# Layer 1's output stage: the order of TensorE's blocks around the value product and the probability turns

## The chip, the cores and the metric

The kernel runs on one core of one Trainium2 chip. The metric is the device time of one launch in microseconds (us). Before the change it is 2760.17 us, the median of 3 runs (2758.69 to 2760.25).

## The reference, cut to what matters

One inference step of a decoder trunk with two layers, for 2048 prompt tokens (16 tiles of 128) and 8 sample tokens. Layer 0 mixes by a gated short convolution, layer 1 by three groups of dilated window attention; beside either stands an attention over 256 memory rows. What the change touches is the end of layer 1, for the prompt:

```python
def dil_layer(x, dil_fn, mem_kv, norm_g, w_in, q_norm_g, mem_q_g, w_out):
    ...
    dil_out = dil_fn(qd).reshape(b, t, D_DIL) * jax.nn.silu(gd)
    q = rms_norm(mq.reshape(b, t, MEM_HEADS, HEAD_DIM), mem_q_g) * (HEAD_DIM ** -0.5)
    mem_out = mem_attend(q, mem_kv).reshape(b, t, D_MEM) * jax.nn.silu(mg)
    out = jnp.concatenate([dil_out, mem_out], axis=-1) @ w_out
    return x + out

def mem_attend(q, mem_kv):
    s = jnp.einsum('bthe,bmhe->bhtm', q, mem_kv[:, :, 0], preferred_element_type=jnp.float32)
    p = jax.nn.softmax(s, axis=-1)
    return jnp.einsum('bhtm,bmhe->bthe', p, mem_kv[:, :, 1].astype(jnp.float32)).astype(q.dtype)
```

`dil_out` is the sum of the three groups' outputs, weighted by their softmax denominators (`combine_groups`). Projections are done in a split form: each operand is a high and a low part, and three products (high by high, high by low, low by high) are summed.

## The kernel before, in words

The engines run programs written out by hand, in order, and meet at counting semaphores; no scheduler orders anything. `out_stage` (line 3085) is called twice, with `conv` true for layer 0 and false for layer 1. It goes over the 16 tiles t = 0 to 15: `first()` for tile 0, then `step(t)` for t = 1 to 15, then a tail. The eight banks of PSUM have fixed roles: bank 0 takes every turn (transpose) of queries, of the mixed rows and of the gated output; banks 1 and 2 the scores; banks 3 and 4 the turned probabilities, with the value product's sums in bank 3 too; bank 6 the left half of the output projection, bank 7 the right half.

The blocks of TensorE (PE) in `step(t)`, by the names used below, with their lines in the kernel before:

- values(t-1), L3652: 8 products of probabilities by memory values. It waits until ScalarE (ACT) and VectorE (DVE) have copied the turned probabilities (`probs_first` L3277, `probs_second` L3546).
- query turn, `turn_query(t)`, L3635 reading `front`: 4 turns into bank 0. It waits for the query's load, for `olo_done` of tile t-2, and for `mlo_done` of tile t-1 (L3757), that is until bank 0's earlier contents have been read.
- right end, `right_end(t-2)`: the last 4 chunks of the right half of tile t-2, 12 products of 128x512 (L129, L130, L131).
- scores(t): 12 products of 128x256, from the turned query's two parts, which ACT (L3350) and DVE (L3520) make.
- output turns, `turn_o(t-1)`, L3635 reading `front_og`: 4 turns into bank 0. They wait for the gate, DVE's L3459, which reads the value product's sums.
- left(t-1): 24 products of 128x512. The second 12 wait for `low_o`, DVE's L3466.
- gather (tiles 4 to 11): sample rows' values, L2674, two instructions, 4 records.
- probability turns, `turn_probs(t)`, L3690: 8 turns.
- mix turns, `turn_mix(t)`, L3635 reading `front_od`: 4 turns into bank 0, of the weighted sum of the groups, which DVE ends with L3447.
- right begin, `right_begin(t-1)`: the first 4 chunks of the right half of tile t-1, 12 products of 128x512.
- `dec_end(t)`: small work on the 8 sample tokens for some t; in layer 1 it is 3 turns at t = 1, 2 at t = 2, 2 at t = 3, 8 of 8x8 at t = 12 (L2682), and two projections of 16 products at t = 13 and 14 (L2694, L2695). `dec.project` waits at t = 13 for DVE's `og_low`, and at t = 14 for DVE's `dec.add(0)` (L2822).

DVE's and ACT's orders matter too. After the mix turns of tile t ACT does `mix_high(t)` (L3329, bank 0 to the high part), behind `probs_first(t)` (L3277). DVE does `mix_low(t)` (L3532, bank 0 less the high part), behind `probs_second(t)`; it is what counts `mlo_done`. Then comes DVE's own `dec_end(t)`: the joins of sample values, `og_low` at t = 13, the two adds from t = 14 on. At the start of the next step DVE does `query_low` (L3520), the gate (L3459), `add_right` (L3478) and the maxima of the scores (L3524), in this order.

Of the kernel before, what the change touches and what calls it, by code (L numbers as in the profile page):

```python
# [3084 lines left out]
def out_stage(core, block, layer, src, x, y, ops_in, x_s, y_s, keys, front=None, remains=None, follow=None, closing=None):  # L3085
# [13 lines left out]
    conv = layer == 0  # L3099
# [11 lines left out]
    def pair_at(t):  # L3111

        return [2 * (t - PAIR0), 2 * (t - PAIR0) + 1] if 0 <= t - PAIR0 < PAIRS else []
    with ExitStack() as st:
# [516 lines left out]
        def _(pe):  # L3631
            def turn(rows):

                for h in range(H):
                    t = pe.transpose(ps[:, 0, h * HD:(h + 1) * HD], rows[:, h * HD:(h + 1) * HD], ident[:, :])  # L3635
                return t

            def project(u, half, chunks):

                for k in chunks:  # L3640
                    m = split3(pe, ps[:, 6 + half, :], cat(0, u)[:, k, :], cat(1, u)[:, k, :],
                               *ops_in.wo(k, half), k == 0, k == KO - 1)
                return m

            def values(t):

                pe.wait_ge(first_done, t + 1)
                pe.wait_ge(second_done, t + 1)
                for h in range(H):
                    for mt in range(MT):  # L3650
                        p, of = pt[:, h * MT + mt, :], v[:, mt, h, :]
                        m = pe.matmul(sums[:, h, :], of if conv else p, p if conv else of, start=(mt == 0),  # L3652
                                      stop=(mt == MT - 1))
                m.then_inc(summed, 1)

            def right_end(t):

                project(t % 2, 1, range(MIX, KO)).then_inc(right_done, 1)

            def turn_o(t):  # L3660

                pe.wait_ge(og_done, t + 1)
                turn(og).then_inc(oturned, 1)

            def left(t):
                if t:
                    pe.wait_ge(mlo_done, t + 1)
                    pe.wait_ge(left_added, t)
                    project(t % 2, 0, range(MIX))
                pe.wait_ge(olo_done, t + 1)  # L3670
                project(t % 2, 0, range(MIX, KO)).then_inc(left_done, 1)

            def right_begin(t):
                pe.wait_ge(right_added, t)
                project(t % 2, 1, range(MIX))

            def scores(t):
                pe.wait_ge(qlo_done, t + 1)
                for h in range(H):
                    at = (h % 2) * MEM  # L3680
                    m = split3(pe, ps[:, 1 + h // 2, at:at + MEM], qt_hi[:, h, :], qt_lo[:, h, :],
                               kt_hi[:, h, :], kt_lo[:, h, :], True, True)
                m.then_inc(scored, 1)

            def turn_probs(t):
                pe.wait_ge(evened if conv else exped, t + 1)
                for h in range(H):
                    for mt in range(MT):
                        at = ((h * MT + mt) % 4) * P
                        m = pe.transpose(ps[:, 3 + h // 2, at:at + P], prob[:, h, mt * P:(mt + 1) * P], ident[:, :])  # L3690
                m.then_inc(pturned, 1)

            def turn_mix(t):
                pe.wait_ge(ops, (t + 1) * COPS)
                turn(od).then_inc(mturned, 1)

            def dec_soft(t):

                if t == SOFT0:
                    pe.wait_ge(dec.exped, 1)  # L3700
                if t == SOFT0 + 1:
                    pe.wait_ge(dec.p_copied, 1)
                if not conv and t == SOFT0 + 2:
                    pe.wait_ge(dec.exped, 2)
                if not conv and t == SOFT0 + 3:
                    pe.wait_ge(dec.p_copied, 2)

            def dec_middle(t):
                for v in pair_at(t - 1):
                    dec.gather(pe, v)  # L3710

            def dec_end(t):
                if conv and t == 0:
                    dec.turn_rows(pe)
                if t == SOFT0 - 1:
                    dec.turn_scores(pe, first_kind)
                if t == SOFT0:
                    dec.turn_probs(pe, first_kind)
                if not conv and t == SOFT0 + 1:
                    dec.turn_scores(pe, "mem")  # L3720
                if not conv and t == SOFT0 + 2:
                    dec.turn_probs(pe, "mem")
                if t == GATED:
                    dec.turn_og(pe)
                if t == GATED + 1:
                    dec.project(pe, 0)
                if t == GATED + 2:
                    dec.project(pe, 1)
# [22 lines left out]
            def turn_query(t):  # L3751
                pe.wait_ge(q_in[t % 2], 16 * (t // 2 + 1))
                if conv:
                    pe.wait_ge(qlo_done, t)
                else:
                    pe.wait_ge(*((olo_done, t - 1) if t > 1 else (qlo_done, 1)))
                    pe.wait_ge(mlo_done, t)  # L3757
                turn(q_b[:, t % 2, :]).then_inc(qturned, 1)

            def step(t):  # L3760
                if conv or t == 1:
                    turn_query(t)
                values(t - 1)
                if not conv and t > 1:
                    turn_query(t)
                if t > 1:
                    right_end(t - 2)
                dec_soft(t)
                scores(t)
                if not conv:  # L3770
                    turn_o(t - 1)
                if t == 1:
                    project(0, 1, range(MIX // 2, MIX))
                left(t - 1)
                dec_middle(t)
                turn_probs(t)
                if not conv:
                    turn_mix(t)
                if t >= 2:
                    right_begin(t - 1)  # L3780
                dec_end(t)
            first()
            for t in range(1, NT):
                step(t)
# [461 lines left out]
```

## Time and profile before

| | us |
|---|---|
| timed runs, median of 3 | 2760.17 (2758.69 to 2760.25) |
| profiled execution, span from first to last instruction | 2756.3 |
| median less span: what lies around it | 3.9 |
| TensorE busy | 2733.2 (99%) |
| VectorE busy | 1799.2 (65%) |
| ScalarE busy | 1135.3 (41%) |
| mean DMA rate | 206 GB/s |

The profile is of one execution. A busy time is the union of an engine's instructions. A matmul's record is longer than its slot, since matmuls are pipelined: the time that a block of them costs is read from the start of its first one to the start of the next block. Layer 1's output stage lies at about 2460 to 2751 us, with one turn of its loop every 18.4 us where there is a gather, and about 16.6 us where there is none and nothing else of the sample tokens.

### The profile page before, as it was taken

Reading aid. Unit: us, or ns where it says so; the run is one execution under the profiler, and the core shown is the slowest. Engines: PE = TensorE matmul, PEld = TensorE weight load, DVE = VectorE, ACT = ScalarE, POOL = GpSimd, SP = SyncE. Lnnn points to the kernel's source line nnn. Section 1 sums busy time; section 2 is a strip of 40 time slices with the busy share of each in tenths; the row PEclk is TensorE's granted clock in tenths of the full one; section 3 lists DMA queues with packets and bytes.
Section 4 is the critical chain, followed back from the end, with each engine's and each line's share of the span. In section 5 each row is a group of like instructions: output and inputs, shape, how many; then the busy total and the mean of one; then the engine's idle time right before and its main releaser. Section 6 shows DMA issues by size and latency. Waiting matters only on the chain.

```text
span 2756.3 us, 38909 instructions
## 1 busy us (share of the span) xinstructions
PE 2733.2 (99%) x13674; PEld 2260.7 (82%) x13674; DVE 1799.2 (65%) x3919; ACT 1135.3 (41%) x3409; POOL 365.7 (13%) x574
## 2 busy tenths in 40 slices
PE   9999999999999999999999999999999999999999
PEld 7788888888887788878887888788888889998787
DVE  7685766768688644335576667876674767777654
ACT  7532221312335234215434353532322359866532
POOL 0011010100101000000011032332423222210000
PEclk9999999999999999999999999999999999999999
DMA  8486545655676644324266676777777789657542
GB/s 280 146 255 208 186 146 193 191 190 157 219 245 198 190 125 149 97 100 147 99 246 227 221 254 231 255 271 269 238 253 265 259 317 322 228 191 247 192 141 90
DMA packets 291466, 567.59 MB, mean 206 GB/s; under 512 B 31568, under 2 KB 90512, under 8 KB 291272
## 3 DMA queue, kind: packets, MB, share of 16 engines
q1 hardware_dynamic: 257032, 462.31, 51.5%
q0 software_dynamic: 34240, 102.80, 10.4%
q8 instruction: 109, 1.79, 0.3%
q14 instruction: 85, 0.70, 0.1%
HBM read 432.28 MB, written 132.72 MB: 205 GB/s over the span
## 4 chain that ended last, share of the span: by engine, by line
PE 91%; DVE 5%; DMA 3%; ACT 1%; issue 1%; SPq 0%; POOL 0%; DVEq 0%; ACTq 0%; POOLq 0%
PE ps L129 25%; PE ps L131 25%; PE ps L130 25%; PE ps L4049 2%; PE ps L3652 2%; DMA tok_b_dram<-shared_o 1%; PE ps L4058 1%; PE ps L3690 1%; PE ps L3635 1%; PE ps L2387 1%; PE ps L2674 1%; PE ps L2958 1%; PE ps L2953 1%; PE ps L1378 1%; PE ps L1377 1%
## 5 line engine op out<-in xcount | busy, mean ns | idle before, releaser
L129 PE MATMUL ps<-b_wp,b_sring 128*128 128x512 f32 x640 | 249.7, 390 | 0.7 <-ACT ps L992 0.5
L131 PE MATMUL ps<-b_wp,b_sring 128*128 128x512 f32 x640 | 249.1, 389 | 0.0
L130 PE MATMUL ps<-b_wp,b_sring 128*128 128x512 f32 x640 | 249.0, 389 | 0.0
L129 PE MATMUL ps<-a_sring,a_wp 128*128 128x512 f32 x512 | 199.3, 389 | 0.0
L131 PE MATMUL ps<-a_sring,a_wp 128*128 128x512 f32 x512 | 199.3, 389 | 0.0
L130 PE MATMUL ps<-a_sring,a_wp 128*128 128x512 f32 x512 | 199.2, 389 | 0.0
L129 PE MATMUL ps<-b_wp,b_xthi 128*128 128x512 f32 x480 | 186.8, 389 | 0.1
L131 PE MATMUL ps<-b_wp,b_xtlo 128*128 128x512 f32 x480 | 186.8, 389 | 0.0
L130 PE MATMUL ps<-b_wp,b_xthi 128*128 128x512 f32 x480 | 186.7, 389 | 0.0
L992 ACT ACTIVATE ps<-shared_o 128x128 f32<-128x128 f32 (+1 forms) x408 | 108.1, 265 | 163.5 <-DVE shared_o L1169 143.5
L1169 DVE TENSOR_TENSOR shared_o<-ps,b_spare 128x512 f32<-128x512 f32 x160 | 109.6, 685 | 88.8 <-PE ps L131 78.2
L129 PE MATMUL ps<-a_xthi,out_cat 128*128 128x512 f32 x384 | 152.7, 398 | 0.1
L870 POOL DMA_DIRECT2D kv_dram<-shared_o x102 | 55.9, 548 | 725.6 <-DVE shared_o L1154 590.5
L131 PE MATMUL ps<-a_xthi,out_cat 128*128 128x512 f32 x384 | 149.9, 390 | 0.0
L130 PE MATMUL ps<-a_xtlo,out_cat 128*128 128x512 f32 x384 | 149.8, 390 | 0.0
L131 PE MATMUL ps<-a_xthi,a_wp 128*128 128x512 f32 x384 | 149.4, 389 | 0.0
L130 PE MATMUL ps<-a_xtlo,a_wp 128*128 128x512 f32 x384 | 149.4, 389 | 0.0
L129 PE MATMUL ps<-a_xthi,a_wp 128*128 128x512 f32 x384 | 149.4, 389 | 0.0
L129 PEld LDWEIGHTS ps<-b_wp,b_sring 128*128 128x128 f32 x640 | 120.1, 188 | 27.4 <-ACT ps L992 1.5
L131 PEld LDWEIGHTS ps<-b_wp,b_sring 128*128 128x128 f32 x640 | 120.1, 188 | 25.0
L130 PEld LDWEIGHTS ps<-b_wp,b_sring 128*128 128x128 f32 x640 | 120.2, 188 | 24.6
L1154 DVE SCALAR_TENSOR_TENSOR shared_o<-shared_o,shared_stat,shared_grow 128x128 f32<-128x128 f32 (+1 forms) x408 | 123.7, 364 | 3.6
(487 smaller groups left out, 6941.1 us busy)
## 6 DMA issues: line engine op xcount, KB each, us to landing
b_sring<-sums_dram SPq DMA_DIRECT2D x160, 512.0 KB, 5.1
a_sring<-sums_a_dram SPq DMA_DIRECT2D x128, 512.0 KB, 5.0
b_raws<-w_b_dram SPq DMA_DIRECT2D x176, 256.0 KB, 4.5
a_raws<-w_a_dram SPq DMA_DIRECT2D x140, 256.0 KB, 4.3
kv_dram<-shared_o POOLq DMA_DIRECT2D x96, 256.0 KB, 3.7
tok_b_dram<-shared_o POOLq DMA_DIRECT2D x96, 256.0 KB, 4.5
front<-tok_b_dram SPq DMA_DIRECT2D x96, 256.0 KB, 3.6
front<-grp_dram SPq DMA_DIRECT2D x48, 260.0 KB, 4.1
```

The source lines that it names most:

```text
L129: pe.matmul(acc, a_hi, b_hi, start=first, stop=False)
L130: pe.matmul(acc, a_hi, b_lo, start=False, stop=False)
L131: return pe.matmul(acc, a_lo, b_hi, start=False, stop=last)
L870: pool.dma_start(dst, o[0:n, i % RING, :]).then_inc(o_out[i % RING], 16)
L992: sq = act.activation(to[:, cols], of[:, cols], ACT.Square, accum_out=stat[0:n, slot, 0, h:h + 1])
L1154: m = dve.scalar_tensor_tensor(out=o[0:n, slot, cols], in0=of[:, cols], scalar=stat[0:n, slot, 2, h:h + 1], in1=grow[0:n, g, cols], op0=AL ...
L1169: dve.tensor_tensor(o[:, i % RING, :], product, with_acc, ALU.add).then_inc(o_done if kinds[i] == "copy" else added, 1)
L1377: pe.matmul(acc, x, w[:, k, 0, :], start=(f != 6 and k == 0), stop=False)
L1378: m = pe.matmul(acc, x, w[:, k, 1, :], start=False, stop=(f != 5 and k == HK - 1))
L2387: m = pe.matmul(ps[0:LOW + S, 0, :], x, wp[:, (j * F + f) % 2, k, part, :], start=(k == 0 and part == 0), stop=(k == HK - 1 and part == 1))
L3652: m = pe.matmul(sums[:, h, :], of if conv else p, p if conv else of, start=(mt == 0), stop=(mt == MT - 1))
L4049: m = pe.matmul(sums_at(s)[:, h, :], pt[:, h, i, :], v_at[key % V][:, cols], start=(i == 0), stop=(i == len(order(s)) - 1))
```

## The change

For layer 1 alone (`conv` false) it moves three of TensorE's blocks inside `step(t)`: the query turn goes to the front of the step, ahead of the value product; the right end goes ahead of the value product too; and the right begin goes ahead of the probability turns. No instruction is added or removed, no wait is added or removed, and neither another engine's program nor layer 0's branch changes.

```diff
             def step(t):
-                if conv or t == 1:
-                    turn_query(t)
+                turn_query(t)
+                if not conv and t > 1:
+                    right_end(t - 2)
                 values(t - 1)
-                if not conv and t > 1:
-                    turn_query(t)
-                if t > 1:
+                if conv and t > 1:
                     right_end(t - 2)
                 dec_soft(t)
                 scores(t)
...
                 left(t - 1)
                 dec_middle(t)
+                if not conv and t >= 2:
+                    right_begin(t - 1)
                 turn_probs(t)
                 if not conv:
                     turn_mix(t)
-                if t >= 2:
+                if conv and t >= 2:
                     right_begin(t - 1)
                 dec_end(t)
```

On TensorE, from the gather of tile 5 on, the program has this before (`front_prob` are the probabilities, `front_od` the mixed rows, `b_spare` under L3652 the turned probabilities and the values, `front` under L3635 the query; the left out rows repeat the three of a chunk):

```order
 L2674 MATMUL ps<-b_spare,dec_sel 8x512 x2
 L3690 MATMUL ps<-ident,front_prob 128x128 x8
 L3635 MATMUL ps<-ident,front_od 128x128 x4
 L129 MATMUL ps<-b_xthi,out_cathi 128x512
...
 L131 MATMUL ps<-b_xthi,out_catlo 128x512
 L3652 MATMUL ps<-b_spare 128x128 x8
 L3635 MATMUL ps<-ident,front 128x128 x4
 L129 MATMUL ps<-b_xthi,out_cathi 128x512
```

and this after, in the same place:

```order
 L2674 MATMUL ps<-b_spare,dec_sel 8x512 x2
 L129 MATMUL ps<-b_xthi,out_cathi 128x512
...
 L3690 MATMUL ps<-ident,front_prob 128x128 x8
 L3635 MATMUL ps<-ident,front_od 128x128 x4
 L3635 MATMUL ps<-ident,front 128x128 x4
 L129 MATMUL ps<-b_xthi,out_cathi 128x512
...
 L131 MATMUL ps<-b_xthi,out_catlo 128x512
 L3652 MATMUL ps<-b_spare 128x128 x8
 L129 MATMUL ps<-b_xtlo 128x256
```

The 12 products of the right begin and the 8 of the value product stood between the mix turns and the next query turn; now the query turn follows the mix turns at once, and the value product stands directly ahead of the scores. At t = 14 the sample rows' second projection stands behind the mix turns, after the change:

```order
 L3690 MATMUL ps<-ident,front_prob 128x128 x8
 L3635 MATMUL ps<-ident,front_od 128x128 x4
 L2694 MATMUL ps<-b_xthi,dec_cat 40x512
 L2695 MATMUL ps<-b_xtlo,dec_cat 40x512
...
 L3635 MATMUL ps<-ident,front 128x128 x4
```

where before the 12 products of the right begin stood between the mix turns and L2694.

## Rows read from the trace of the kernel before

**Rows 1.** The page: the span, and part 1, each engine's busy time.

```profile
span 2756.3 us, 38909 instructions
...
PE 2733.2 (99%) x13674; PEld 2260.7 (82%) x13674; DVE 1799.2 (65%) x3919; ACT 1135.3 (41%) x3409; POOL 365.7 (13%) x574
```

**Rows 2.** Windows of the output stage: busy of PE, PEld, DVE, ACT, POOL; PEclk; DMA.

```profile
2526.37:2544.79 18.42, 18.42 (x103) 14.58 (x102) 12.84 (x32) 12.61 (x41) 0.00 (x0) 1.00 0.70 231
2564.00:2730.00 166.00, 165.95 (x921) 133.34 (x920) 99.84 (x266) 67.47 (x212) 0.00 (x0) 1.00 0.48 154
```

**Rows 3.** Timeline, step 5 into 6: start, length (us), engine, line, operation, idle before.

```profile
2543.86 1.09 PE L3690 MATMUL ps<-ident,front_prob 128*128 128x128 f32 x8
...
2544.79 0.60 PE L3635 MATMUL ps<-ident,front_od 128*128 128x128 f32 x4
...
2544.99 0.60 ACT L3277 ACTIVATE b_spare<-ps 128x512 f32<-128x512 f32 x1 [0.71 <-PE ps L3690]
...
2544.99 0.69 DVE L3546 COPY b_spare<-ps 128x512 f32<-128x512 f32 x1 [1.38 <-PE ps L3690]
...
2545.14 0.48 PE L129 MATMUL ps<-b_xthi,out_cathi 128*128 128x512 f32 x1
...
2545.48 0.59 ACT L3329 ACTIVATE out_cathi<-ps 128x512 fp32r<-128x512 f32 x1
...
2546.10 0.69 DVE L3532 TENSOR_TENSOR out_catlo<-ps,out_cathi 128x512 fp32r<-128x512 f32 x1 [0.43 <-ACT out_cathi L3329]
...
2547.77 0.39 PE L131 MATMUL ps<-b_xthi,out_catlo 128*128 128x512 f32 x1
...
2548.00 1.95 PE L3652 MATMUL ps<-b_spare 128*128 128x128 f32 x16
...
2549.78 0.60 PE L3635 MATMUL ps<-ident,front 128*128 128x128 f32 x4
```

**Rows 4.** Timeline, the last value product and the gate behind it.

```profile
2734.26 1.95 PE L3652 MATMUL ps<-b_spare 128*128 128x128 f32 x16
...
2736.34 1.13 DVE L3459 SCALAR_TENSOR_TENSOR front_og<-ps,front_stat,front 128x128 f32<-128x128 f32 x4 [2.00 <-PE ps L3652]
```

**Rows 5.** Timeline, step 14: scores, output turns, and DVE beside them.

```profile
2702.23 0.28 PE L129 MATMUL ps<-b_xtlo 128*128 128x256 f32 x1
...
2702.43 0.69 DVE L3478 TENSOR_TENSOR out_x<-ps,out_x 128x512 f32<-128x512 f32 x1 [0.42 <-PE ps L131]
...
2703.67 0.60 PE L3635 MATMUL ps<-ident,front_og 128*128 128x128 f32 x4
...
2703.86 1.23 DVE L3524 TENSOR_REDUCE front_stat<-ps 128x4 f32<-128x1024 f32 x1 [0.74 <-PE ps L131]
...
2705.90 0.68 DVE L3466 TENSOR_TENSOR out_catlo<-ps,out_cathi 128x512 fp32r<-128x512 f32 x1
...
2706.86 0.39 PE L129 MATMUL ps<-b_xthi,out_cathi 128*128 128x512 f32 x1
```

**Rows 6.** Timeline, step 14: probability and mix turns, the sample rows' sum.

```profile
2709.58 1.03 PE L3690 MATMUL ps<-ident,front_prob 128*128 128x128 f32 x8
...
2709.90 0.69 DVE L3447 TENSOR_TENSOR front_od<-front_od,front 128x512 f32<-128x512 f32 x1
...
2710.65 0.66 PE L3635 MATMUL ps<-ident,front_od 128*128 128x128 f32 x4
...
2712.58 0.67 DVE L2822 TENSOR_TENSOR b_spare<-ps,b_spare 8x512 f32<-8x512 f32 x1
```

**Rows 7.** Windows of 1 us where TensorE's clock rose and where it fell.

```profile
4.50:5.50 1.00, 1.00 (x7) 1.00 (x6) 0.00 (x0) 0.43 (x1) 0.00 (x0) 1.00 1.03 418
...
7.50:8.50 1.00, 1.00 (x12) 1.00 (x11) 0.71 (x2) 1.00 (x2) 0.00 (x0) 1.00 1.04 399
...
923.00:924.00 1.00, 1.00 (x7) 1.00 (x7) 0.00 (x0) 0.19 (x1) 0.00 (x0) 0.58 1.04 397
```

**Rows 8.** Timeline, TensorE's idle time between the stages of layer 0.

```profile
920.38 1.11 PE L3635 MATMUL ps<-ident,out_q 128*128 128x128 f32 x4 [6.24 <-DMA out_q<-tok_a_dram]
```


## The prediction

> **What bounds the kernel now.** I read the page first. Its part 1 shows TensorE busy for 2733.2 of 2756.3 us, against 65% for VectorE (DVE) and 41% for ScalarE (ACT) [rows 1]. So the only time that counts is TensorE's, and a wait added to it is paid in full. The view by windows says the same of the stage that is changed: one turn of the loop is 18.42 us, all of it busy, and the stretch from 2564 to 2730 us is idle for 0.05 us in 166, at a granted clock of 1.00 [rows 2]. DVE is free for 5.6 us of a turn. There is thus nearly nothing to gain in this stage from a better order; the question is whether the new order adds waits. For that I read the timeline of one turn, with TensorE, ACT and DVE side by side, and look at what has to happen between two blocks that now stand next to each other.
>
> **The query turn, which now follows the mix turns.** Both write bank 0, so the query turn waits until ACT and DVE have read the mixed rows. Before, the chain ran in the shade of other work: the probability turns start at 2543.86 and end at 2544.95, ACT copies them from 2544.99, makes the high part from 2545.48 to 2546.07, and DVE the low part from 2546.10 to 2546.79 [rows 3]. Beside it TensorE did the right begin (from 2545.14) and the value product (from 2548.00), and it came to the query turn at 2549.78, 3.0 us after the low part was there [rows 3]. Now neither block is in between. The query turn could issue at 2545.14, where the right begin stood, but is released at 2546.79 and some 0.06 (DVE's product ends at 2710.59 and the mix turns that wait for it start at 2710.65 [rows 6]), so at 2546.85: a wait of 1.71 us. The chain cannot start earlier, since its head is the turns themselves: moving the right begin ahead delays turns and chain alike. Nothing that was waited for before is saved by it, except as below.
>
> Behind the waiting query turn stand, on TensorE, the right end, the value product and the scores; their inputs were ready, so all of them come 1.71 us later. This happens behind the mix turns of t = 1 to 14:
> - t = 4 to 11: 8 x 1.71 = 13.7.
> - t = 1, 2, 3 and 12: there the small sample turns of `dec_end` stand in between and cover part of it. They are 3, 2, 2 and 8 short turns. By the eight full turns that take 0.93 from start to start (2543.86 to 2544.79 [rows 3]) two or three are 0.2 to 0.35, and eight at most 0.93; I take 0.6 for them, as they are smaller. At t = 1 DVE has two small clears ahead, and the wait of the value product for its copy goes too; I put both at nothing. 1.71 x 4 less 0.35, 0.2, 0.2 and 0.6: 5.5.
> - t = 13: the sample projection waits for DVE's `og_low`, which is queued behind the low part. That is a DVE operation on few columns, between nothing and the 0.69 of a full one [rows 3]; I take 0.2, since it is small: 1.9. The projection itself then covers the query turn.
> - t = 14: the projection waits for the first half of the sample rows' sum, L2822, 0.67 long and right behind the low part [rows 6]. It adds 0.6: 2.3.
> - t = 15: the value product comes right behind the mix turns, with DVE's copy of 0.69 in front of it [rows 3]. The probability turns take 1.03, the copy is done 1.81 after their start, while TensorE would be free at about 1.2: 0.6.
>
> Together 13.7 + 5.5 + 1.9 + 2.3 + 0.6 = 24.0.
>
> **The value product ahead of the scores.** The gate (DVE) reads the sums of the value product, and the output turns wait for the gate. Before, right end and scores lay between, some 4.2 us. Now the scores alone do. The gate begins 0.13 after the product's end, that is 2.08 after its start, and takes 1.13 [rows 4]; with 0.06 the turns are released 3.27 after the product's start. TensorE arrives after the product's 1.78 (2548.00 to 2549.78 [rows 3]), about 0.1 for a change of kind, and the scores' 1.44 (2702.23 to 2703.67 [rows 5]): 3.32. So the wait is just hidden. DVE's next work is late too: `add_right` (0.69) used to run during the scores and now starts behind the gate. It ends some 3.8 after the product's start, while the maxima could start at 3.5 (1.63 after the scores do, 2703.86 less 2702.23 [rows 5]), so they are up to 0.3 late. The low part of the output then comes as much later; it had ended at 2706.58, for products issued at 2706.86 [rows 5], so 0.28 of slack, less 0.06. Both are ties. Lower bound 0, upper bound 0.3 in each of 14 turns (4.2); I take 0.05, being nearest to the rows as they stand: 0.7.
>
> **Cheap parts.** A first product behind turns takes 0.48 against 0.39 in the steady run (2545.14 against 2547.77 [rows 3]), so a change of kind costs about 0.1. Where there is a gather, the blocks used to form three groups of that kind of work and now form four (probability, mix and query turns together; the value product; the output turns; the gather). 8 turns by 0.12: +1.0, from 0 to 2. Against it: in the 6 steps of t = 2, 3 and 12 to 15 the mix turns were held up by DVE's product. They start 1.07 after the probability turns in step 14 [rows 6], and 0.93 after them where they are not held [rows 3]; with the shorter entry behind products about 0.2 is lost. The right begin, 12 x 0.23 = 2.8 us, now gives DVE this time: -1.2. The right begin itself needs bank 7 read by `add_right` of tile t-2, which runs during the left half or before it, at least 5 us earlier: nothing. ACT and DVE have the same programs and SyncE's loads hang on the gate, which comes earlier than the query is wanted by most of a turn: nothing.
>
> **Sum.** 24.0 + 0.7 + 1.0 - 1.2 = 24.5 us. The profiled execution's span was 2756.3, so this makes it 2780.8; the median of the timed runs lies 3.9 above the span, and 2760.2 + 24.5 = 2784.7 us, 0.9% slower.
>
> **The clock.** The granted clock fell where TensorE stood still for 6.24 us [rows 8] and it was still 0.58 at 923 us, 2.6 us after work had come back [rows 7]. By this an idle time of 1.7 us between dense blocks is far from it, and rows of the start speak for it too: between 4.5 and 8.5 us TensorE did almost nothing but turns, and the rate went from 7 to 12 in a microsecond [rows 7], so turns alone brought the clock from its lower level (1.2 GHz) to its upper one (2.4 GHz). The Trainium skill, "TensorE: Matmul & The Clock Gate", Part 4 (PE-mode transpose), says the opposite: transposes don't count as a busy TensorE does. By that rule each step would hold one stretch without counted work, of probability, mix and query turns and the wait. The trace does not agree with it; what it would make of the time is rival 4.
>
> **The rivals.**
> 1. The forecast: the query turn waits for the mixed rows' low part once in each step, with ties elsewhere. 2784.7. Chance 0.87.
> 2. The gate becomes a second wait. If releases are later by 0.3 or more than the rows say, output turns and the second half of the left products each wait: 14 x (0.4 to 1.0) = 6 to 14 more, 2790 to 2799. For it: 0.05 us of slack in one place and nothing in the other. Against: after each query turn's wait DVE has had 1.7 us more and comes to the gate free. Chance 0.07.
> 3. The other side: not slower. The place is DVE's and ACT's queue around the mix turns; the right begin in front of them gives these engines 2.8 us, which ends the 0.2 in six steps and the wait of the first value product, worth 1.4 us: 2758.8. It decides only if the query turn's wait is below 0.1 us a step. For it: both engines have idle time in each turn. Against: their work on bank 0 follows the mix turns, and the low part starts 0.03 after the high part ends [rows 3], so no slack shortens it. Chance 0.04.
> 4. The clock falls once in each step. Each fall by the rows of 920 us costs half of the 3.5 us that TensorE worked at the lower level (920.38 to about 923.9), 1.75 us: 14 more such, 24.5 on top, 2809. For it: the wait stands amid turns. Against: the rates at the start [rows 7]. Chance 0.02.
>
> **How the numbers follow.** The likeliest is 2784.7. Low end: if TensorE takes up the pipelined 0.25 at the end of each block (a record of 0.60 against a slot of 0.35), the 14 waits cost 3.5 less, and with the seams at nothing some 3 more go: 2777. High end: 4.2 from the ties, 1 from the seams and 2 of rival 2: 2792. A difference from no change shows from 0.2% on, 5.5 us, so 2777 is far on the slower side. Slower: 0.96 (forecasts 1, 2 and 4); same 0.025 and faster 0.015 share rival 3.
>
> **What would show it.** In the profile after, the waits of TensorE should list the query turn's line behind DVE's low part (`out_catlo`) with 11 to 14 waits of about 1.4 to 1.5 us each (the idle time is counted from the record's end, 0.25 after the slot), and one for the sample projection behind its sum at about 2 us; a turn with a gather should take some 20.2 us instead of 18.42, and stay at clock 1.00. The value product should start behind the right end. If there is no wait behind `out_catlo`, the main step is wrong; if the output turns wait behind the gate's line by more than 0.2 a step, the tie was misjudged.

## The result

The changed kernel takes 2786.03 us (median of 4 runs, 2784.25 to 2788.43) against 2760.11 before (4 runs, 2758.69 to 2760.25): ratio 1.0096, 95% interval 1.0083 to 1.0109, so it is 25.9 us slower. The forecast was 2784.7, with 2777 to 2792 as its range. The page after (to be held against [rows 1]):

```profile
span 2782.1 us, 38909 instructions
...
PE 2737.6 (98%) x13674; PEld 2260.5 (81%) x13674; DVE 1800.2 (65%) x3919; ACT 1135.4 (41%) x3409; POOL 367.2 (13%) x574
```

TensorE's busy time is nearly what it was (+4.4 us), the span is 25.8 us longer: the difference is idle time of TensorE. (The timed run of this profile, 2784.25 us, lies 2.1 above its span; the 3.9 given for the kernel before also holds that its profiled execution was faster than the median.) The view of waits, TensorE alone, from 2462 us on, says where (the columns are the time waited for in all, how often, and the longest):

```profile
PE ps L3635 <- DVE out_catlo L3532: 17.4, 12, 1.6
PE ps L2694 <- DVE b_spare L2822: 2.0, 1, 2.0
PE ps L2694 <- DVE dec_cat L2813: 1.6, 1, 1.6
PE ps L129 <- DVE out_catlo L3466: 0.5, 2, 0.3
PE ps L3652 <- DVE b_spare L3546: 0.4, 1, 0.4
```

The first row is the query turn behind DVE's low part of the mixed rows, in 12 steps. These five rows hold 21.9 us, 21.4 of them in waits that the change made or made longer (the first three and the last); before, the same view had none above 0.3. The windows of one turn with a gather, and of a stretch of some nine turns, which answer to [rows 2]:

```profile
2554.28:2574.66 20.38, 18.82 (x103) 14.49 (x101) 12.77 (x32) 11.36 (x37) 0.00 (x0) 1.00 0.55 186
2510.00:2690.00 180.00, 166.24 (x897) 128.91 (x896) 105.90 (x272) 86.97 (x283) 0.00 (x0) 1.00 0.51 169
```

A turn is 20.38 us instead of 18.42, of which 18.82 are busy, at the same granted clock of 1.00. The timeline of that turn, which answers to [rows 3] and, from the value product on, to [rows 4, 5]:

```profile
2553.41 1.03 PE L3690 MATMUL ps<-ident,front_prob 128*128 128x128 f32 x8
...
2554.28 0.60 PE L3635 MATMUL ps<-ident,front_od 128*128 128x128 f32 x4
...
2554.48 0.60 ACT L3277 ACTIVATE b_spare<-ps 128x512 f32<-128x512 f32 x1 [3.41 <-PE ps L3690]
...
2554.97 0.59 ACT L3329 ACTIVATE out_cathi<-ps 128x512 fp32r<-128x512 f32 x1
...
2555.60 0.69 DVE L3532 TENSOR_TENSOR out_catlo<-ps,out_cathi 128x512 fp32r<-128x512 f32 x1 [0.42 <-ACT out_cathi L3329]
...
2556.43 0.63 PE L3635 MATMUL ps<-ident,front 128*128 128x128 f32 x4 [1.56 <-DVE out_catlo L3532]
...
2556.82 0.48 PE L129 MATMUL ps<-b_xthi,out_cathi 128*128 128x512 f32 x1
...
2559.66 1.95 PE L3652 MATMUL ps<-b_spare 128*128 128x128 f32 x16
...
2561.36 0.36 PE L129 MATMUL ps<-b_xtlo 128*128 128x256 f32 x1
...
2561.56 0.28 PE L130 MATMUL ps<-b_xtlo 128*128 128x256 f32 x1
...
2561.74 1.13 DVE L3459 SCALAR_TENSOR_TENSOR front_og<-ps,front_stat,front 128x128 f32<-128x128 f32 x4 [1.06 <-PE ps L3652]
...
2562.78 0.68 DVE L3478 TENSOR_TENSOR out_x<-ps,out_x 128x512 f32<-128x512 f32 x1
...
2562.92 0.66 PE L3635 MATMUL ps<-ident,front_og 128*128 128x128 f32 x4
...
2563.38 1.22 DVE L3524 TENSOR_REDUCE front_stat<-ps 128x4 f32<-128x1024 f32 x1
...
2565.41 0.68 DVE L3466 TENSOR_TENSOR out_catlo<-ps,out_cathi 128x512 fp32r<-128x512 f32 x1
...
2566.19 0.46 PE L129 MATMUL ps<-b_xthi,out_cathi 128*128 128x512 f32 x1
```

What to see: the probability turns begin at 2553.41, and the chain behind them is link for link the one of before (copy, high part, low part, 0.60, 0.59 and 0.69). The query turn starts at 2556.43, 0.14 after the low part ends, and its row carries the wait, 1.56 us. Then the right end, the value product and at once the scores. Below, the gate ends at 2562.87 and the output turns start at 2562.92; the low part of the output ends at 2566.09 and the 13th left product starts at 2566.19. Both are the ties of the forecast, and both are just lost, by about 0.1.

For the comparisons below two lengths are used, free of the up to 2.9 us by which the earlier stages differ from run to run. The **stage** is the span less the start of the first probability turns (L3690, at 2463.70 before and 2463.90 after). A **turn** is the time from one step's output turns to the next's. A turn with a gather is one of t = 4 to 11.

| kernel | time, median us | kernel before beside it | ratio, 95% | stage, us | turn with a gather, us |
|---|---|---|---|---|---|
| before | 2760.11 | | | 292.6 | 18.42 |
| changed | 2786.03 | 2760.11 | 1.0083 to 1.0109 | 318.2 | 20.39 |
| e1_begin_only | 2771.63 | 2759.71 | 1.0026 to 1.0056 | 304.4 | 19.59, later 19.15 |
| e2_query_first | 2760.61 | 2759.71 | 0.9994 to 1.0013 | 293.8 | 18.43 |
| e3_values_late | 2764.02 | 2759.71 | 1.0006 to 1.0024 | 297.4 | 18.60 |
| e4_other_bank | 2769.13 | 2759.71 | 1.0021 to 1.0045 | 303.9 | 19.58, later 18.6 |
| d1_behind | 2776.78 | 2761.36 | 1.0043 to 1.0071 | 308.7 | 19.69 |
| d2_behind | 2766.97 | 2761.36 | 1.0013 to 1.0031 | 300.2 | 19.02 |
| b1_one_ahead | 2759.41 | 2761.36 | 0.9984 to 1.0002 | 292.0 | 18.45 |
| e7_joins_later | 2767.44 | 2759.24 | 1.0017 to 1.0040 | 298.9 | 18.63 |
| e8_add_later | 2760.05 (one run) | 2759.24 | | 294.6 | 18.50 |

### The profile page after: what moved, and what is told of

Its sections match the earlier page's. It is cut to its first block, busy times and chain, and to the rows that moved or that the text cites. A ratio compares the mean times of both kernels' runs of the same rounds, so it can differ in the third digit from the quotient of the medians.

```text
span 2782.1 us, 38909 instructions
## 1 busy us (share of the span) xinstructions
PE 2737.6 (98%) x13674; PEld 2260.5 (81%) x13674; DVE 1800.2 (65%) x3919; ACT 1135.4 (41%) x3409; POOL 367.2 (13%) x574
## 4 chain that ended last, share of the span: by engine, by line
PE 89%; DVE 5%; DMA 3%; ACT 2%; issue 1%; SPq 0%; POOL 0%; DVEq 0%; ACTq 0%
PE ps L129 25%; PE ps L131 25%; PE ps L130 25%; PE ps L4050 2%; PE ps L3652 2%; PE ps L4059 1%; PE ps L3690 1%; PE ps L2387 1%; PE ps L3635 1%; PE ps L2674 1%; DMA tok_b_dram<-shared_o 1%; PE ps L2953 1%; PE ps L2958 1%; PE ps L1378 1%; PE ps L1377 1%
```

## The experiments

The theory, A: the mix turns and the query turn use one PSUM bank. What stood between them covered the time in which ACT and DVE read it, and the change took both covers away. B: the cost lies in the value product directly ahead of the scores, which makes the gate late. C: it lies in moving the right begin, through seams (places where one kind of work follows another, and the first product takes longer).

### The three moves apart

**The right begin alone.** Against the kernel before:

```diff
                 left(t - 1)
                 dec_middle(t)
+                if not conv and t >= 2:
+                    right_begin(t - 1)
                 turn_probs(t)
                 if not conv:
                     turn_mix(t)
-                if t >= 2:
+                if conv and t >= 2:
                     right_begin(t - 1)
```

> The kernel before with one of the three moves alone: the right begin goes ahead of the probability turns; value product, query turn and right end stay as they were. Theory A (the loss is the query turn that follows the mix turns at once and waits for bank 0): the value product of 1.8 us stands between them, so the query turn comes 3.6 us after the start of the probability turns and the low part is there after 3.0: no wait behind the low part. What stays is the value product waiting for DVE's copy of the turned probabilities, 0.6 a step at t = 4 to 11 and 15 and half of that at t = 2 and 3, and the two sample projections, 1.7 and 2.1, less 1.2 for mix turns that no longer wait for their input: +8 to +10 us. Rival B (the cost is the value product that was put directly ahead of the scores, so that gate and output turns are late): this kernel does not do that, about 0. Rival C (the right begin's move costs by itself, through the seams between kinds of work): +20 or more.

Measured: +11.9 us, the stage +11.8. TensorE's waits:

```profile
PE ps L3652 <- DVE b_spare L3546: 4.5, 12, 0.4
PE ps L2694 <- DVE b_spare L2822: 2.0, 1, 2.0
PE ps L2694 <- DVE dec_cat L2813: 1.6, 1, 1.6
PE ps L129 <- DVE b_xtlo L3520: 0.8, 4, 0.3
```

The query turn doesn't wait, as A says, and B's 0 and C's 20 are both wrong. The size was missed by 2 to 4 us: I had the value product's wait at 0.6 and it is 0.4 in the record and about 0.7 in the turn, and I had not seen the last row, the scores behind the query's low part, in the steps in which DVE has four joins ahead of it (turns of 19.59 against 19.15 where it has two).

**The query turn alone ahead of the value product.**

```diff
             def step(t):
-                if conv or t == 1:
-                    turn_query(t)
+                turn_query(t)
                 values(t - 1)
-                if not conv and t > 1:
-                    turn_query(t)
                 if t > 1:
```

> The kernel before with the query turn put ahead of the value product, nothing else moved: the right begin still follows the mix turns and the right end still follows the value product. Theory A: 12 products of the right begin (2.9 us) lie between mix and query turns, the query turn comes 4.1 us after the start of the probability turns against 3.0 for the low part: no wait, except at t = 1, where there is no right begin, 1.1 us. +0.5 to +1.5 us. Rival B: 0. A rival by which it is the query turn's place ahead of the value product that costs: about +20 us.

Measured: +0.9 us, which can't be told from nothing, the stage +1.2. The only wait that is new is the forecast one at t = 1, where no right begin stands between:

```profile
PE ps L3635 <- DVE out_catlo L3532: 1.3, 1, 1.3
```

So the place of the query turn is free as long as the right begin follows the mix turns.

**The front of the step changed, the right begin in its old place.** This holds the move of the query turn, as in e2_query_first, and the swap of right end and value product. Against the changed kernel:

```diff
-                if not conv and t >= 2:
-                    right_begin(t - 1)
                 turn_probs(t)
                 if not conv:
                     turn_mix(t)
-                if conv and t >= 2:
+                if t >= 2:
                     right_begin(t - 1)
```

> The changed kernel with the right begin put back behind the mix turns: query turn, right end, value product, scores stay in the changed order. Theory A: the wait for the low part is gone but at t = 1 (1.1 us), and what stays is what the changed order of the step's front costs by itself, some 0.2 a step by the changed kernel's timeline (scores +0.12, output turns +0.07, second half of the left products +0.07, value product -0.08): +3 to +5 us. Rival B: nearly the whole loss stays, +20 us or more.

Measured: +4.3 us, the stage +4.8; a turn with a gather is 18.60. The waits:

```profile
PE ps L3635 <- DVE out_catlo L3532: 1.3, 1, 1.3
PE ps L129 <- DVE out_catlo L3466: 0.5, 2, 0.3
```

In the stage the query turn's move costs 1.2 us, the whole front of the step 4.8 (these 1.2 in it), the right begin 11.8, and all together 25.6. Front and right begin make only 16.6: it takes the right begin and the value product both away from behind the mix turns to lay the whole chain bare. B is a real but small term, 0.18 in a turn with a gather.

### How much cover the chain wants

The changed kernel with one, and with two, of the right begin's four chunks (0.69 us each) behind the mix turns:

```diff
                 if not conv and t >= 2:
-                    right_begin(t - 1)
+                    right_part(t - 1)
                 turn_probs(t)
                 if not conv:
                     turn_mix(t)
+                if not conv and t >= 2:
+                    right_more(t - 1)
```

(`right_part` does the first three, or two, chunks, `right_more` the rest.)

> The changed kernel, but one of the right begin's four chunks (3 products, 0.69 us) goes back behind the mix turns, between them and the query turn. Theory A (the loss is the missing cover of the chain that reads bank 0): each wait of the query turn shrinks by the chunk's time and a seam, from 1.80 to 1.0 in the steps with a gather, and the two waits of the sample projections and the last value product's alike: 14 x 0.8 + 0.5 = 11.5 less than the changed kernel, +14 us against the kernel before. Rival C (moving the right begin costs by its seams, whichever part is moved): the split adds seams, so no less than +25. Rival D (the wait is a threshold, any block in between ends it): +5.

> As the one before, with two of the four chunks behind the mix turns (1.38 us). Theory A: the waits of the query turn shrink to about 0.3 with a gather and vanish elsewhere, the sample projections' to 0.2 and 0.6; what stays is the front of the step (0.2 a step, from the run with the right begin put back): +4 to +6 us. Rival C: +25 or more. Rival D: +5, the same as with one chunk.

Measured: +15.4 and +5.6 us. The waits with one chunk behind, and with two:

```profile
PE ps L3635 <- DVE out_catlo L3532: 9.7, 12, 1.3
PE ps L2694 <- DVE b_spare L2822: 1.3, 1, 1.3
PE ps L2694 <- DVE dec_cat L2813: 0.9, 1, 0.9
```

```profile
PE ps L3635 <- DVE out_catlo L3532: 2.6, 9, 1.3
PE ps L2694 <- DVE b_spare L2822: 0.7, 1, 0.7
PE ps L2694 <- DVE dec_cat L2813: 0.2, 1, 0.2
```

| chunks behind the mix turns | stage less before, us | waits behind L3532, L2822, L2813, L3546, us | rest, us |
|---|---|---|---|
| 0 (changed kernel) | 25.6 | 21.4 | 4.2 |
| 1 | 16.1 | 11.9 | 4.2 |
| 2 | 7.6 | 3.5 | 4.1 |
| 4 (e3_values_late) | 4.8 | 1.3 | 3.5 |

Each of the first two chunks takes 8.5 to 9.5 us off, 0.6 to 0.7 for each of 14 steps: as much of a wait as the chunk lasts, until the wait is used up. That excludes C (the loss would have stayed) and a threshold. The expectation for one chunk was 1.4 us of wait too low, since I had let a seam shrink the wait as well; the wait shrinks by the chunk alone. The rest is not one thing: a wait's record is 0.24 us shorter than what it costs a turn (1.56 against 1.80, see below), and the front of the step costs some 0.2 a turn by itself, as the run with all four chunks back shows. The first three rows also hold the gain of the mix turns in six steps, about 1 us; the last does not.

### The bank

The changed kernel in its own order, with the mix turns in bank 2, where the scores' second half has been read by then. ACT and DVE read them there, and the wait for the low part goes from the query turn to the scores:

```diff
-                turn(od).then_inc(mturned, 1)
+                for h in range(H):
+                    m = pe.transpose(ps[:, 2, h * HD:(h + 1) * HD], od[:, h * HD:(h + 1) * HD], ident[:, :])
+                m.then_inc(mturned, 1)
...
                 pe.wait_ge(qlo_done, t + 1)
+                if not conv:
+                    pe.wait_ge(mlo_done, t)
...
-                    pe.wait_ge(mlo_done, t)
+                    if t == 1:
+                        pe.wait_ge(mlo_done, t)
```

> The changed kernel, its order kept, but the mix turns write bank 2 and not bank 0 (the scores' second bank, free from the exponentials to the next scores), so the query turn no longer waits for the low part; the scores wait for it. Theory A: the wait behind the low part goes, 1.8 us in each of 8 steps and 1.1 to 1.5 in four. But the query turn is then 1.8 us earlier while ACT and DVE are not: ACT makes the query's high part behind a small exponential that waits for DVE's maximum, which stands behind the joins of the sample values; by the changed kernel's timeline the low part of the query is there 7.3 us after the start of the probability turns and the scores would come at 6.2. So about 1.1 of the 1.8 comes back as a wait of the scores behind the query's low part in the 8 steps with joins, and the sample projections' 1.7 and 2.1 stay: +10 to +16 us, with no wait of the query turn. Rival B or C (the loss has nothing to do with bank 0): +25 as in the changed kernel. If the join queue is not the next one late: +5 to +7.

Measured: +9.4 us, just under the expected 10 to 16, the stage +11.3. The wait behind `out_catlo` L3532 has gone from the list, and another has come:

```profile
PE ps L129 <- DVE b_xtlo L3521: 2.7, 3, 0.9
PE ps L2694 <- DVE b_spare L2822: 2.0, 1, 2.0
PE ps L2694 <- DVE dec_cat L2813: 1.6, 1, 1.6
```

The timeline of a turn with four joins shows what is late instead (L3693 are the probability turns, L3636 the query turn, which now starts 0.44 after the mix turns' start; L2800 is the last join, L3322 and L3351 are ACT's small exponential and the query's high part, L3521 its low part):

```profile
2529.33 1.03 PE L3693 MATMUL ps<-ident,front_prob 128*128 128x128 f32 x8
...
2530.64 0.60 PE L3636 MATMUL ps<-ident,front 128*128 128x128 f32 x4
...
2534.17 0.69 DVE L2800 TENSOR_TENSOR b_spare<-b_spare 128x512 f32<-128x512 f32 x1
...
2535.18 0.21 ACT L3322 ACTIVATE front_cstat<-front_cstat 128x12 f32<-128x12 f32 x1 [3.69 <-DVE front_cstat L3412]
...
2535.30 0.58 ACT L3351 ACTIVATE b_xtlo<-ps 128x512 fp32r<-128x512 f32 x1
...
2535.91 0.69 DVE L3521 TENSOR_TENSOR b_xtlo<-ps,b_xtlo 128x512 fp32r<-128x512 f32 x1 [0.76 <-ACT b_xtlo L3351]
...
2536.66 0.39 PE L129 MATMUL ps<-b_xtlo 128*128 128x256 f32 x1 [0.86 <-DVE b_xtlo L3521]
```

The query stands in bank 0 from 2531.2 on, but ACT comes to it at 2535.30, behind the exponential that waits for DVE's maximum, which stands behind the joins. So 0.86 us of the 1.56 come back as a wait of the scores. It does so in the turns of t = 4 to 6, and for 0.54 us in that of t = 3, and not in the expected eight: from t = 7 on DVE has fewer joins, and a turn is 18.6. The order was kept and the bank alone was changed, and 14 us of 25.6 went: that shows the bank. Of the 11.3 us that stay, 3.6 are the sample projections, whose wait was never the bank's.

Another 1.5 us have nothing to do with the order. At t = 14 the 16 products of the sample projection, which come after the wait of 2.05 us behind L2822, take 5.30 us from start to start of the next block (2723.14 to 2728.44) and 3.74 in the changed kernel. Two windows, one inside them and one at their end, give the reason in the column of the granted clock, 0.50 against 1.00:

```profile
2724.00:2725.00 1.00, 1.00 (x3) 0.37 (x2) 0.09 (x1) 0.00 (x0) 0.00 (x0) 0.50 0.09 16
...
2727.00:2728.00 1.00, 1.00 (x6) 0.48 (x5) 0.00 (x0) 0.00 (x0) 0.00 (x0) 1.00 0.00 0
```

TensorE had done the probability and mix turns from 2719.62 on and stood idle from 2721.09 to 2723.14; the clock was at its lower level (1.2 GHz) from about 2723.5 to 2726.9, and the products then start 0.43 apart instead of 0.23. The changed kernel, e1_begin_only and e7_joins_later wait 2.0 us at the same place and keep a granted clock of 1.00, so the fall belongs to this execution and not to the order; what decides it is open.

**The joins moved behind the low part of the output**, in that kernel:

```diff
-                for v in pair_at(t):
+                for v in pair_at(t) if conv else ():
                     dec.join(dve, v)
...
                     low_o(t - 1)
+                for v in () if conv else pair_at(t - 1):
+                    dec.join(dve, v)
```

> The run with the mix turns in bank 2, with DVE's joins of the sample values moved from the end of a step to behind the low part of the output in the next step. Theory A says that after bank 0 the joins are the next thing that is late: the turn of the three or four steps with joins of dilated values was 1.1 longer than it could be, since the query's low part stood behind four joins. Those waits of the scores behind the query's low part (2.7 us in all) should be gone: 2.7 to 3.5 us off the time from layer 1's output stage on, which was 303.9 us there, so 300.5 to 301.2, against 292.6 in the kernel before; the whole run at +7 to +8. If the query's low part was late for another reason (its copy on ACT): no change, or a wait behind the copy.

Measured: +8.2 us, the stage 298.9. The scores' wait is gone:

```profile
PE ps L2694 <- DVE b_spare L2822: 2.0, 1, 2.0
PE ps L2694 <- DVE dec_cat L2813: 1.6, 1, 1.6
PE ps L129 <- DVE out_catlo L3467: 0.5, 2, 0.3
```

Turns with four joins went from 19.58 to 18.63. The stage lost 5.1 us where 2.7 to 3.5 were expected. 3.7 of it is in the five turns around these joins: an idle time of 0.86 in the record is 0.95 of a turn, and the scores of t = 4 had waited too, for 0.54 us in the turn of t = 3, which the view of waits does not put down to `b_xtlo` and the 2.7 leaves out (they start 0.10 after the query's low part ends). 1.5 is in one turn, t = 14 (24.10 us in the kernel with the other bank, 22.55 here and 22.51 in the changed one): the fallen clock of the run before, which has nothing to do with the joins. Without it the stage lost 3.5.

### The ties

In the kernel with the right begin in its old place, DVE's sum of the right half goes behind the low part of the output:

```diff
-                if t >= 2:
+                if conv and t >= 2:
                     add_right(t - 2)
...
                     low_o(t - 1)
+                if not conv and t >= 2:
+                    add_right(t - 2)
```

> The run with query turn, right end, value product in the changed order and the right begin in its old place, with one DVE operation moved: the sum of the right half (0.69 us) goes behind the low part of the output instead of ahead of the maxima of the scores. In that run a turn with a gather is 18.59 us against 18.42 in the kernel before, and its timeline puts 0.07 of it on the second half of the left products, which waits for the low part of the output, 0.07 on the output turns behind the gate, the rest on the seam between value product and scores. By this the wait of the left products goes and a turn is 18.52, and the turns around t = 3 and 4, 17.16 and 17.75, lose the 0.2 of their wait too. If all of the 0.17 is seams between kinds of work on TensorE: 18.59 again.

Measured by its profile: a turn with a gather is 18.50 instead of 18.60, the six without one lose 0.26 to 0.59 each (17.16 instead of 17.75 the most), and the stage is 294.6 instead of 297.4. Without the move the low part of the output ends 0.10 before the product that waits for it:

```profile
2561.93 0.68 DVE L3466 TENSOR_TENSOR out_catlo<-ps,out_cathi 128x512 fp32r<-128x512 f32 x1
...
2562.71 0.46 PE L129 MATMUL ps<-b_xthi,out_cathi 128*128 128x512 f32 x1
```

with it, in a turn whose output turns start at 2555.51 instead of 2559.44, it ends 2.87 after them and not 3.17:

```profile
2557.70 0.68 DVE L3466 TENSOR_TENSOR out_catlo<-ps,out_cathi 128x512 fp32r<-128x512 f32 x1
```

So with a gather 0.1 of the 0.18 was this wait, and the remaining 0.08 is the seams and the output turns behind the gate, which these runs don't part. That the turns without a gather lose more may be because DVE's weighted sum, and with it the mix turns, come behind the late low part and have no gather to hide in; the right begin stands behind the mix turns in this kernel and gives them no time. That part is argued, not shown.

### Towards a faster kernel

The one gain in sight was the 0.2 for which the mix turns wait in six steps. The kernel before with one chunk of the right begin ahead of the probability turns, three behind the mix turns, and the front as it was:

```diff
+                if not conv and t >= 2:
+                    right_part(t - 1)
                 turn_probs(t)
                 if not conv:
                     turn_mix(t)
-                if t >= 2:
+                if not conv and t >= 2:
+                    right_more(t - 1)
+                if conv and t >= 2:
                     right_begin(t - 1)
```

(here `right_part` is one chunk and `right_more` three.)

> The kernel before with one chunk of the right begin (0.69 us) ahead of the probability turns and three behind the mix turns, the front of the step as it was. It tries for the one thing that the change could gain: in six steps (t = 2, 3 and 12 to 15) the mix turns wait 0.2 us for DVE's product. Theory A: these go, and no wait comes, since the query turn still comes well after the low part; -1.2 us, less a seam in the eight steps with a gather and 0.3 at t = 14, so -1 to +0.5 us, not to be told from no change. A rival by which any work put ahead of the probability turns delays the chain and is paid: 14 x 0.7, +10 us.

Measured: 2759.41 against 2761.36 us, ratio 0.9984 to 1.0002, which doesn't exclude no change. The stage is 0.6 us shorter: the six turns get shorter by 0.09 to 0.22 each (0.95 together) and those with a gather longer by 0.04 each. No version here beats the kernel before by more than can be measured.

## Why the prediction was right, and which sizes were off

By its own steps, with the sizes from the turns of the two profiles (changed less before):

- **The query turn waits once a step.** Right. The 8 turns with a gather are longer by 1.94 to 2.03, 15.8 us in all; the forecast had 1.71 + 0.12 + 0.05 = 1.88 for each, 15.0. The wait itself was the term that was too small: it is 1.80. The query turn starts 3.02 after the probability turns, where [rows 3] gave 2.99; but it would have come after 1.22 and not 1.28, since behind products the probability turns take 0.87 and not the 0.93 that they take behind a gather. The 3.02 is near the 2.99 by two errors that nearly cancel: the low part ends 2.88 after the start of the probability turns and not 2.93, and its release takes 0.14 and not 0.06. The view of waits has the forecast 11 to 14 waits, 12 of them, at up to 1.56. The bank as the cause is shown by e4_other_bank, the missing cover by the dose of chunks.
- **t = 1, 2, 3 and 12.** These turns are longer by 1.13, 1.50, 1.70 and 0.93. The forecast had 1.41, 1.36, 1.36 and 0.96, with 0.05 for the ties in each and the gain of the mix turns taken off the last three: 0.3 long at t = 1, 0.1 and 0.3 short at t = 2 and 3. At t = 1 a wait of the value product of 0.16 us for its copy went, which I had put at nothing. At t = 3 the second half of the left products waits 0.23 us for the low part of the output as well, the tie that I had at 0.05.
- **t = 13, 14 and 15.** 1.72, 2.13 and 0.61; the forecast, with the ties and the gain of the mix turns in it, had 1.75, 2.15 and 0.4: right within about 0.2. The rows of the last two, which answer to [rows 4, 6]:

```profile
2738.99 0.43 PE L2694 MATMUL ps<-b_xthi,dec_cat 128*40 128x512 f32 x1 [2.05 <-DVE b_spare L2822]
...
2759.90 2.02 PE L3652 MATMUL ps<-b_spare 128*128 128x128 f32 x16 [0.44 <-DVE b_spare L3546]
```

- **The mix turns, no longer held up.** Right: b1_one_ahead, which puts one chunk ahead and moves nothing else, takes 0.95 us from those six turns, the forecast had 1.2.
- **The value product ahead of the scores, and the seams.** The sum was right with a gather and its split wrong. I had 0.05 for the ties and 0.12 for the seams, 0.17; the front of the step costs 0.18 by e3_values_late, of which 0.1 is the tie at the low part of the output by e8_add_later. I had worked out a delay of the maxima of up to 0.3 and a slack of 0.22 and then taken a value between nothing and the bound, where the difference of the two, 0.08, was at hand. In the changed kernel the maxima start 2.02 after the scores and not 1.63, so they are 0.39 late, and with the slack of 0.28 that leaves 0.1.
- **The rivals.** Rival 2 had its place right, and its size is a fraction of its price with a gather. Rival 3, the other side, fell with the first row of the waits. Rival 4 fell too: the granted clock is 1.00 in the turn and in the stretch from 2510 to 2690 us, and the 128x512 products start every 0.23 us, although each turn has the probability, mix and query turns and the wait in one piece. By the Trainium skill, "TensorE: Matmul & The Clock Gate", Part 4 (PE-mode transpose), turns don't count as work for the clock; this trace shows no cost of that kind.
- **The clock.** Its conclusion held in this profile, its argument gave too much room. That an idle time of 1.7 us is far from a fall was taken from the idle time of 6.24 us alone; e4_other_bank has a fall behind turns and a wait of 2.05 us, at 1.5 us of cost, where rival 4 had 1.75 for one fall. No run parts the turns from the wait as what brought it on. And [rows 7] give a granted clock of 1.00 in both windows of the start: that the clock was at its lower level there was worked out from the rate of the turns, and the column doesn't show it.

Sum: forecast +24.5; measured +25.6 in the stage, +25.8 in the span, +25.9 in the medians. The missing 1.1 us are mostly the wait's 0.09 in 8 turns and the 0.3 at t = 3.

## What to carry to other kernels

Before moving a block ahead on an engine that is busy all the time, ask what the block was covering: two writers of one buffer stand next to each other only at the price of the readers in between, here 1.8 us a step, and work of that length between them ends that wait, if the work doesn't itself wait for something near (with the value product as the only cover it waited for its copy, some 0.7 a turn). The price can be read off the old timeline: the end of the last reader against the moment at which the second writer would issue. Where two covers stand in a row, as here from t = 2 on, neither taken away alone brings the wait of the second writer; taking both does.

## What the runs showed of the hardware

- The first product of the scores takes 0.20 us until the next one starts (2561.36 to 2561.56 in the changed kernel), now that it stands behind the value product, and the block of scores 1.56 from start to start, of which a few hundredths can be the output turns' wait for the gate; behind the projection's products it was 1.44 [rows 5].
- The eight probability turns take 0.87 us from start to start behind 128x512 products of the projection and 0.93 behind the gather [rows 3]; so a block's price depends on its forerunner by some 0.1.
- An idle time of 1.56 us in the record costs 1.80 of a turn, because records of turns overlap their successors by 0.25.
- The granted clock can fall to 0.50 in the middle of dense work: in e4_other_bank behind 1.5 us of turns and a wait of 2.05 us, at a cost of 1.5 us. In three other profiles the same wait left it at 1.00, so one profile doesn't show whether a kernel is safe from it.
